# Chunk loop outside, product loop inside, in the projection jobs of a two-layer diffusion backbone

## Chip, cores and metric

One core of one Trainium2 chip runs the whole program. The metric is the device time of one execution in microseconds. The kernel before takes 2644.59 us (median of 3 runs, 2643.29 to 2647.23).

## What is computed

Two layers work on 1024 latent tokens and 256 context tokens with 1024 channels. In each layer a modulated input `u` goes through one wide input projection. Its columns feed grouped-query attention, a short convolution, a conformer convolution, SiLU gates and three merge gates. The three branch outputs are projected to 1024 channels, merged by the gates, projected once more and normalised. In short:

```python
u_lat = h_lat * (1.0 + scale[:, None, :]) + shift[:, None, :]
p_lat = _split_proj(u_lat @ w_in[l])
...
br_a = (o_attn * jax.nn.silu(z_a)) @ w_pa
br_b = (s_b * _depthwise_conv(s_c * s_h, w_sc) * jax.nn.silu(z_s)) @ w_ps
br_c = (hc * jax.nn.silu(z_c)) @ w_pc + b_pc
merged = jax.nn.sigmoid(g_a) * br_a + jax.nn.sigmoid(g_b) * br_b + jax.nn.sigmoid(g_c) * br_c
return merged @ w_o
```

The last layer needs only the keys and values of the context, so most of its work runs over 1024 tokens and not 1280.

## The kernel before

**Three products for one.** Every projection is a matrix product in float32, made of three products in the type fp32r: high part of the weights times high part of the input (`w_hi`, `hi`), low part of the weights times high part of the input (`w_lo`, `hi`), and high part of the weights times low part of the input (`w_hi`, `lo`). GpSimd makes the two parts of each weight tile (L692, L694); ScalarE and VectorE make those of the inputs.

**Jobs.** A projection job (`job`) makes 128 output channels for all tokens of its group. It runs over the tiles of 128 input channels, `k` = 0 to 7 (0 to 3 for the branch projections, called M jobs below), and each such step calls `products`. The tokens are cut into chunks of at most 512, each of which adds up in a PSUM bank of its own: 1280 tokens are chunks of 512, 512 and 256; 1024 tokens two of 512; 768 tokens one of 512 and one of 256; 512 tokens one chunk. In `products` (matmul on L830) the outer loop `a` runs over the three products and the inner one over the chunks. So a step of 1280 tokens is nine matmuls: `w_hi` against three chunks, `w_lo` against three, `w_hi` against three. Two slots of three banks each take turns, one for the job at work and one for the job whose result is being read.

**Steps by width.** In layer 0 there are 48 steps of 1280 tokens in the first six jobs, 256 in the 32 jobs from the attention gate to the last conformer gate (job numbers 30 to 61 of the layer), and 96 in the 24 M jobs; layer 1 adds 8 in its value job. That makes 408 steps with three chunks. Layer 1 has 376 steps with two chunks of 512 (24, 256 and 96). 72 steps have 768 tokens (64 in the output projection of layer 0, 8 in the first job of layer 1). The other jobs have one chunk: the output projection's first group in layer 0 and both groups in layer 1.

**Waits.** A job waits ahead of its first matmul for its slot, and ahead of steps 0 and K/2 for the halves of its weight tile; a hook (`before_k`) may wait, or put a transpose or a statistics matmul (L910) ahead of a step. Inside a step there is no wait. The job's last matmul raises the semaphore that its readers wait for.

**Another loop that makes the same three products.** The merge-gate projections run in slices between the matmuls of attention (`gate_matmul`, L1018), and ahead of layer 1. There one chunk at a time is done: its 24 matmuls (8 tiles of input channels, and for each `w_hi`, `w_lo`, `w_hi`) follow one another into the same bank.

TensorE also does scores (L1059), turns probabilities (L1070), multiplies them with the values (L1083), and sums the modulation (L915, L925).

In the profile a weight load has a row of its own, as PEld.

Of the kernel before, what the change touches and what calls it, by code (L numbers as in the profile page):

```python
# [84 lines left out]
def chunks(n):  # L85
    return [(c, min(512, n - c)) for c in range(0, n, 512)]
# [11 lines left out]
def group(l, g):  # L98

    return (0, GRP) if g == 0 else (GRP, TL[l] - GRP)  # L100
# [220 lines left out]
def build(nc, hT_in, cvec, wmod0, wmod, w8, w4, vecs, gains, rope, ident_in, outT):  # L321
    with ExitStack() as ctx:
# [79 lines left out]
        def split_of(n):  # L402

            l, i = tile_of(n)
            j = (i - I_OUT) % KD
            if l == DEPTH - 1 and i >= I_OUT and j < len(keep):
                return okh[j], okl[j]
            return wh[n % 2], wl[n % 2]
# [411 lines left out]
        def _(pe):  # L820
            mmul = nc.tensor.matmul

            def products(n, T, k, hi, lo, first, last, which=(0, 1, 2), c0=0, s0=0):

                at = SLOT[n % 2] + s0
                w_hi, w_lo = split_of(n)
                for a in which:
                    w, x = ((w_hi, hi), (w_lo, hi), (w_hi, lo))[a]
                    for c, m in chunks(T):
                        ins = mmul(PS[:, at + c:at + c + m], w[:, k * P:(k + 1) * P], x[:, k, c0 + c:c0 + c + m],  # L830
                                   start=(first and a == 0), stop=(last and a == 2))
                return ins

            def job(n, T, hi, lo, before_k=None, c0=0):
                K = wide(tile_of(n)[1]) // P
                par = n % 2
                if jobs_of(n) > 1:
                    pe.wait_ge(sfree[par], jobs_of(n) - 1)
                for k in range(K):
                    if k % (K // 2) == 0 and not is_kept(n):  # L840
                        pe.wait_ge(wsplit[par], n // 2 * 2 + k // (K // 2) + 1)
                    if before_k is not None:
                        before_k(k)
                    ins = products(n, T, k, hi, lo, k == 0, k == K - 1, c0=c0)
                ins.then_inc(mm[par], 1)

            def first_jobs():

                def high(n, k):
                    if k % 4 == 0:  # L850
                        pe.wait_ge(wsplit[n], k // 4 + 1)
                    pe.wait_ge(s_ufp, k + 1)
                    products(n, TALL, k, Uh, Ul, k == 0, False, (0, 1))

                def low(n, k):
                    pe.wait_ge(s_u, k + 1)
                    return products(n, TALL, k, Uh, Ul, False, k == KD - 1, (2,))
# [95 lines left out]
            for l in range(DEPTH):  # L953
                j0 = J0[l]
                T = TL[l]
# [237 lines left out]
                c0, w = group(l, 0)  # L1193
# [16 lines left out]
                c0, w = group(l, 1)  # L1210
# [1013 lines left out]
```

## Time and profile before

| | |
|---|---|
| Median of 3 runs | 2644.59 us |
| Span of the profiled execution | 2640.3 us |
| Difference between the two | 4.3 us |
| TensorE busy | 2601.4 us, 99% |
| Weight loads busy | 2153.6 us, 82% |
| VectorE, ScalarE, GpSimd busy | 67%, 32%, 39% |
| Share of the chain that ended last, TensorE | 93% |
| of it L830 and L1018 | 52% and 22% |

The span runs from the first to the last instruction. The ends of matmuls are modelled, and a matmul's duration overlaps with that of the next; what a matmul takes of TensorE's time is read from the distance between two starts, or from a long piece of the chain divided by its matmuls. A few records of matmuls can be missing.

### The profile page before, as it was taken

Reading aid. Unit: us, or ns where it says so; the run is one execution under the profiler, and the core shown is the slowest. Engines: PE = TensorE matmul, PEld = TensorE weight load, DVE = VectorE, ACT = ScalarE, POOL = GpSimd, SP = SyncE. Lnnn points to the kernel's source line nnn. Section 1 sums busy time; section 2 is a strip of 40 time slices with the busy share of each in tenths; the row PEclk is TensorE's granted clock in tenths of the full one; section 3 lists DMA queues with packets and bytes.
Section 4 is the critical chain, followed back from the end, with each engine's and each line's share of the span. In section 5 each row is a group of like instructions: output and inputs, shape, how many; then the busy total and the mean of one; then the engine's idle time right before and its main releaser. Section 6 shows DMA issues by size and latency. Waiting matters only on the chain.

```text
span 2640.3 us, 32561 instructions
## 1 busy us (share of the span) xinstructions
PE 2601.4 (99%) x13236; PEld 2153.6 (82%) x13236; DVE 1762.6 (67%) x1849; ACT 856.2 (32%) x1272; POOL 1025.4 (39%) x883
## 2 busy tenths in 40 slices
PE   7999999999999999999999999999999999999997
PEld 5888888888887888888888788888888888887776
DVE  4756666665119988946657865777773399875756
ACT  3334444444100000035323433555552000006314
POOL 3732121212244334334576772211224455553560
PEclk9999999999999999999999999999999999999999
DMA  6011111111265111124343512111112211113442
GB/s 275 33 66 43 48 51 40 43 48 51 84 211 198 33 40 36 37 90 150 132 144 126 190 44 72 39 43 36 42 47 80 80 48 48 48 56 132 138 130 88
DMA packets 75748, 220.48 MB, mean 84 GB/s; under 512 B 8528, under 2 KB 13904, under 8 KB 74576
## 3 DMA queue, kind: packets, MB, share of 16 engines
q1 hardware_dynamic: 55008, 181.95, 20.2%
q10 hardware_dynamic: 20592, 36.46, 3.7%
q8 instruction: 105, 1.72, 0.3%
q14 instruction: 43, 0.35, 0.0%
HBM read 173.29 MB, written 45.09 MB: 83 GB/s over the span
## 4 chain that ended last, share of the span: by engine, by line
PE 93%; DVE 3%; POOL 1%; ACT 1%; issue 1%; DMA 1%; ACTq 0%; SPq 0%; DVEq 0%; POOLq 0%
PE PS L830 52%; PE PS L1018 22%; PE PS L1059 6%; PE PS L1083 6%; PE PS L1070 5%; POOL wl L694 1%; PE PS L925 1%; PE PS L910 1%; DVE e L1970 1%; PE PS L904 0%; POOL wh L692 0%; DMA vec<-vecs 0%; PE PS L1046 0%; ACT Z L1655 0%; DVE Z L2090 0%
## 5 line engine op out<-in xcount | busy, mean ns | idle before, releaser
L692 POOL CAST wh<-wraw 128x512 fp32r<-128x512 f32 (+1 forms) x394 | 329.7, 837 | 936.4 <-PE PS L830 586.8
L694 POOL TENSOR_TENSOR wl<-wraw,wh 128x512 fp32r<-128x512 f32 (+1 forms) x394 | 569.1, 1444 | 31.6
L1905 DVE SCALAR_TENSOR_TENSOR cv<-hc,vec,cv 128x1024 f32<-128x1024 f32 x360 | 436.1, 1238 | 8.7
L830 PE MATMUL PS<-Uh,wh 128*128 128x512 f32 (+1 forms) x1536 | 427.1, 374 | 6.8 <-ACT Uh L1277 5.6
L830 PE MATMUL PS<-Uh,wl 128*128 128x512 f32 (+1 forms) x1536 | 420.8, 370 | 0.0
L830 PE MATMUL PS<-Ul,wh 128*128 128x512 f32 (+1 forms) x1536 | 418.8, 370 | 0.0
L1870 DVE TENSOR_TENSOR PTl<-PS,PTh 128x512 fp32r<-128x512 f32 x328 | 226.9, 692 | 242.6 <-ACT PTh L1396 241.2
L1018 PE MATMUL PS<-Uh,wh 128*128 128x512 f32 (+1 forms) x960 | 357.7, 373 | 4.1 <-ACT stgP L1583 2.5
L1018 PE MATMUL PS<-Uh,wl 128*128 128x512 f32 (+1 forms) x960 | 357.4, 372 | 0.0
L1018 PE MATMUL PS<-Ul,wh 128*128 128x512 f32 (+1 forms) x960 | 357.3, 372 | 0.0
L1396 ACT ACTIVATE PTh<-PS 128x512 fp32r<-128x512 f32 x328 | 196.6, 599 | 433.7 <-PE PS L1070 432.2
L830 PEld LDWEIGHTS PS<-Uh,wh 128*128 128x128 f32 x1536 | 266.8, 189 | 63.7 <-issue 10.8
L830 PEld LDWEIGHTS PS<-Ul,wh 128*128 128x128 f32 x1536 | 266.4, 188 | 53.6 <-issue 1.2
L830 PEld LDWEIGHTS PS<-Uh,wl 128*128 128x128 f32 x1536 | 267.2, 189 | 52.5
L769 POOL CAST qT<-qT 64x1024 fp32r<-64x1024 f32 x36 | 37.9, 1053 | 507.0 <-DVE qT L1823 507.0
L1832 DVE TENSOR_REDUCE nm<-PS 128x1 f32<-128x1280 f32 (+1 forms) x144 | 195.7, 1364 | 37.2 <-PE PS L1059 35.7
L1018 PEld LDWEIGHTS PS<-Uh,wh 128*128 128x128 f32 x960 | 180.6, 188 | 40.7 <-POOL wl L694 4.3
L1018 PEld LDWEIGHTS PS<-Ul,wh 128*128 128x128 f32 x960 | 180.7, 188 | 34.5
L1018 PEld LDWEIGHTS PS<-Uh,wl 128*128 128x128 f32 x960 | 180.7, 188 | 34.1
L1070 PE MATMUL PS<-ident,Pr 128*128 128x128 f32 x1312 | 196.4, 272 | 1.3 <-issue 0.7
L1070 PEld LDWEIGHTS PS<-ident,Pr 128*128 128x128 f32 x1312 | 162.0, 140 | 41.5 <-issue 2.1
L1059 PE MATMUL PS<-kT,qT 128*128 128x512 f32 (+1 forms) x800 | 184.8, 366 | 0.7 <-ACT Pr L1373 0.2
(171 smaller groups left out, 3567.2 us busy)
## 6 DMA issues: line engine op xcount, KB each, us to landing
wraw<-w SPq DMA_DIRECT2D x156, 512.0 KB, 3.5
graw<-stg ACTq DMA_DIRECT2D x88, 256.0 KB, 2.0
wmB<-wmod SPq DMA_DIRECT2D x32, 512.0 KB, 6.7
e<-graw SPq DMA_DIRECT2D x24, 640.0 KB, 3.9
wraw<-w SPq DMA_DIRECT2D x48, 256.0 KB, 4.1
e<-graw SPq DMA_DIRECT2D x24, 512.0 KB, 3.6
wmA<-wmod SPq DMA_DIRECT2D x8, 1024.0 KB, 17.2
hL<-hT_in SPq DMA_DIRECT2D x8, 640.0 KB, 19.7
```

The source lines that it names most:

```text
L692: nc.gpsimd.tensor_copy(hi[:, s], wraw[par][:, s]).then_inc(whi[par], 1)
L694: nc.gpsimd.tensor_tensor(lo[:, s], wraw[par][:, s], hi[:, s].bitcast(F32), ALU.subtract).then_inc(wsplit[par], 1)
L769: nc.gpsimd.tensor_copy(qT[un % 2][HD:P], qT[un % 2][0:HD].bitcast(F32)).then_inc(s_qd, 1)
L830: ins = mmul(PS[:, at + c:at + c + m], w[:, k * P:(k + 1) * P], x[:, k, c0 + c:c0 + c + m], start=(first and a == 0), stop=(last and a == 2))
L1018: ins = mmul(PS[:, FB[x % 2]:FB[x % 2] + m], w[n % 2][:, k * P:(k + 1) * P], u[:, k, c:c + m], start=(r == 0), stop=(r == 23))
L1059: ins = mmul(PS[:, s0 + c:s0 + c + m], qT[un % 2][:, a, h * P:(h + 1) * P], kT[:, g, k0 * P + c:k0 * P + c + m], start=(a == 0), stop=(a = ...
L1070: ins = nc.tensor.transpose(PS[:, PT0[bank] + h * P:PT0[bank] + (h + 1) * P], Pr[:, un % 2, h, kt * P:(kt + 1) * P], ident[:])
L1083: ins = mmul(PS[:, O0:O0 + 512], Vt[:, k0 + kt, g, :], x[b][:], start=(kt == 0 and a == 0), stop=(kt == nk - 1 and a == 1))
L1396: fn(PTh[(sb + step) % 3][:], PS[:, PT0[bank]:PT0[bank] + 512], ACT.Copy).then_inc(pt_hi[bank], 1)
L1832: nc.vector.reduce_max(nm[:, m:m + 1], PS[:, s0:s0 + nk * P], AX_X, negate=True).then_inc(s_nm, 1)
L1870: tt(PTl[b][:], PS[:, PT0[bank]:PT0[bank] + 512], PTh[b][:].bitcast(F32), ALU.subtract).then_inc(pt_free[bank], 1)
L1905: ins = stt(cv[:, i, c0:c0 + n], hc[:, i, CPAD * who + c0 + tap:CPAD * who + c0 + tap + n], vec[:, l, wt:wt + 1], cv[:, i, c0:c0 + n], ALU ...
```

## The change

The two loops of `products` change places. The same matmuls are issued, with the same operands and flags; their order within one step is another.

```diff
-                for a in which:
-                    w, x = ((w_hi, hi), (w_lo, hi), (w_hi, lo))[a]
-                    for c, m in chunks(T):
+                for c, m in chunks(T):
+                    for a in which:
+                        w, x = ((w_hi, hi), (w_lo, hi), (w_hi, lo))[a]
                         ins = mmul(PS[:, at + c:at + c + m], w[:, k * P:(k + 1) * P], x[:, k, c0 + c:c0 + c + m],
                                    start=(first and a == 0), stop=(last and a == 2))
```

With 1280 tokens a step is then `w_hi`, `w_lo`, `w_hi` against the first chunk, the same against the second, and the same against the third.

## Rows read from the trace of the kernel before

**Rows 1.** The page: engines, granted clock in tenths, chain by engine and line.
```profile
PE 2601.4 (99%) x13236; PEld 2153.6 (82%) x13236; DVE 1762.6 (67%) x1849; ACT 856.2 (32%) x1272; POOL 1025.4 (39%) x883
PEclk9999999999999999999999999999999999999999
PE 93%; DVE 3%; POOL 1%; ACT 1%; issue 1%; DMA 1%; ACTq 0%; SPq 0%; DVEq 0%; POOLq 0%
```
**Rows 2.** Groups by line: name, shapes, count, busy us, mean ns, idle before.
```profile
L830 PEld LDWEIGHTS PS<-Uh,wh 128*128 128x128 f32 x1536 | 266.8, 189 | 63.7 <-issue 10.8 <-ACT Uh L1277 2.8
L830 PE MATMUL PS<-Uh,wh 128*128 128x512 f32 x1216 | 389.4, 399 | 6.8 <-ACT Uh L1277 5.6 <-issue 1.3
L830 PE MATMUL PS<-Uh,wh 128*128 128x256 f32 x320 | 89.7, 280 | 0.0
```
**Rows 3.** Chain in time order, layer 0: start us, length us, line, matmuls.
```profile
699.04 70.24 PE PS L830 x360
...
787.60 13.77 PE PS L830 x72
...
882.81 263.40 PE PS L830 x1378
...
1147.70 0.86 PE PS L910 x2
...
1275.90 53.93 PE PS L830 x281
```
**Rows 4.** Timeline of TensorE at 714 us, start us, length us: three chunks.
```profile
714.88 0.74 PE L830 MATMUL PS<-Uh,wh 128*128 128x512 f32 x3
715.45 0.74 PE L830 MATMUL PS<-Uh,wl 128*128 128x512 f32 x3
...
718.37 0.75 PE L830 MATMUL PS<-Uh,wh 128*128 128x512 f32 x3
```
**Rows 5.** Timeline of TensorE at 900 us, the same form of step.
```profile
900.43 0.73 PE L830 MATMUL PS<-Uh,wl 128*128 128x512 f32 x3
...
903.30 0.73 PE L830 MATMUL PS<-Uh,wh 128*128 128x512 f32 x3
```
**Rows 6.** Chain, layer 1: gate chunks of 512, jobs of two chunks, M jobs.
```profile
1607.63 5.58 PE PS L1018 x24
...
2030.65 348.81 PE PS L830 x1500
...
2425.29 56.02 PE PS L830 x240
```
**Rows 7.** Timeline of TensorE: a gate chunk of 256 and the matmul after it.
```profile
680.53 0.28 PE L1018 MATMUL PS<-Uh,wh 128*128 128x256 f32 x1
680.65 0.28 PE L1018 MATMUL PS<-Uh,wl 128*128 128x256 f32 x1
...
683.37 0.39 PE L1018 MATMUL PS<-Uh,wh 128*128 128x512 f32 x1
```
**Rows 8.** Timeline of TensorE in the output projection, 768 tokens, two chunks.
```profile
1381.86 0.51 PE L830 MATMUL PS<-Mh,wl 128*128 128x512 f32 x2
...
1387.47 0.52 PE L830 MATMUL PS<-Ml,wh 128*128 128x512 f32 x2
```
**Rows 9.** Timeline of TensorE in layer 1's output projection, one chunk, kept weights.
```profile
2544.62 0.39 PE L830 MATMUL PS<-Mh,okh 128*128 128x512 f32 x1
...
2546.66 0.39 PE L830 MATMUL PS<-Mh,okh 128*128 128x512 f32 x1
```
**Rows 10.** Timeline at 1500 us: matmuls and weight loads side by side.
```profile
1500.45 0.39 PE L830 MATMUL PS<-Uh,wh 128*128 128x512 f32 x1
1500.45 0.19 PEld L830 LDWEIGHTS PS<-Uh,wl 128*128 128x128 f32 x1
1500.68 0.39 PE L830 MATMUL PS<-Uh,wl 128*128 128x512 f32 x1
```

## Prediction

> **What bounds the kernel now.** First the page: TensorE is busy for 99% of the span, its granted clock is in the highest tenth in all 40 slices, and 93% of the chain that ended last is TensorE [rows 1]. L830, which the change touches, is the largest part of it. So time moves only if the pace of TensorE's matmuls moves. Then the groups by line: L830 issues as many weight loads as matmuls (1536 loads for the 1216 + 320 matmuls of one product) [rows 2]; the chunks of one weight tile do not share a load now. Last the timeline and the pieces of the chain, for the distance between starts, which is the pace. A load starts with the matmul before its own and takes 0.19 us, while the next matmul starts 0.23 us later [rows 10]: it is covered.
>
> The pace shows something that no wait explains: layer 0's step of nine matmuls has two speeds. Between 699.04 and 769.28 us, 360 matmuls (40 steps) take 70.24 us, 1.756 us a step with the start [rows 3]; inside, six groups of three take 718.37 - 714.88 = 3.49 us, 0.582 us a group [rows 4]. Later five groups take 903.30 - 900.43 = 2.87 us, 0.574 us a group [rows 5], and the 154 steps from 882.81 to 1147.70 us take 264.89 us, 1.720 us each [rows 3]. The matmuls, operands and code are the same; the stretch changes its speed after an interruption and keeps it. The slow speed is 1.750 us a step (three groups of 0.583; the row at 699.04 has its start-up in it), the fast one 1.720. Fast are the 202 steps from 787.60 to 1147.70 and the 32 steps of the last eight M jobs, whose 281 matmuls on the chain from 1275.90 take 53.93 us, 1.727 us for nine [rows 3]. So 234 of the 408 three-chunk steps are fast and 174 slow. Why is not in the profile; I call it a locked pace, since it stays once it is there.
>
> **The change part by part.** *Instructions, waits, queues.* Nothing is added or removed: the same matmuls and loads per step, no wait within a step, no DMA, no other engine touched. The first matmul of a step uses the same weights and chunk, and the last is the same instruction (third product, last chunk), so slot, weight and job semaphores fall at the same places in the order. Cost: nothing, on every engine but TensorE.
>
> *Which bank follows which.* Before, successive matmuls go to different banks; after, three in a row add into one. The gate chunks do this 24 times in a row: 5.58 / 24 = 232.5 ns each [rows 6], against 348.81 / 1500 = 232.5 ns in layer 1's jobs, where banks alternate [rows 6]. Cost: zero.
>
> *Which weights follow which.* Before, a weight tile is used two or three times in a row; after, it changes at nearly every matmul. The gate chunks change it at every one, for the same 232.5 ns. Cost: zero in layer 1: 376 steps of 6 x 232.5 ns before and after. The Trainium skill ("TensorE: Matmul & The Clock Gate", Step-by-step: what each phase is for) speaks against this change: weights should be loaded once and used by several matmuls. By its load figure, some 107 ns for 128 columns, the 4 more changes of a three-chunk step and 2 more of a two-chunk step (408 x 4 + 448 x 2 = 2528) would cost an estimated 270 us if nothing hid them. The rows disagree with the premise: every matmul has its load already, and it is hidden.
>
> *Narrow chunks side by side.* Before, the 256-wide matmul of a group stands between two of 512; after, three of 256 follow each other, with less time to cover a load of 0.19 us. The gate chunk of 256 is the row for it: 24 matmuls from 680.53 to 683.37 us, 2.84 us, 118.3 ns each [rows 7]; gate chunks elsewhere run to 118.9. In 768-token steps, where 256 stands between 512s, 16 pairs take 1387.47 - 1381.86 = 5.61 us, 350.6 ns a pair [rows 8], and 232.5 + 118.5 = 351 ns. So nothing for the 72 steps of that kind.
>
> *The pace of a three-chunk step.* No row has six matmuls of 512 and then three of 256 with changing weights. From the gate rows it is 6 x 232.5 + 3 x 118.6 = 1751 ns. The bounds: 1720 ns if the locked pace holds in the new order, and 1757 ns by the slowest long row in the three-product streams, 56.02 / 240 = 233.4 ns [rows 6]. I take 1751, since the gate rows have the new order but for the width changes. The locked pace appears with changing weights too, in layer 1's output projection, nine matmuls in 2546.66 - 2544.62 = 2.04 us, 226.7 ns [rows 9], but those weights lie in other buffers; the gate chunks, with the buffers of the jobs, do not show it.
>
> *Sum.* 234 steps lose 1751 - 1720 = 31 ns: +7.3 us. 174 steps lose 1 ns: +0.2 us. Layer 1, the 72 narrow steps and one-chunk jobs: 0. That is 2640.3 + 7.5 = 2647.8 us of span, and with the 4.3 us around it 2652.1 us, 0.28% more than the median.
>
> **The rivals.** *The fast share stays (not slower).* If the locked pace depends on the mix of widths in a step and the place where a stretch restarts, and not on the order, about 234 steps stay at 1.720 us and nothing moves: 2644.6 us. For it: the same code has both paces, and restarts decide. Against it: runs of 512s with the jobs' weight buffers never show it. It decides from the point where more than about 70 of 408 steps are locked: below that the loss is above 5.3 us. A change that does nothing measurable ends here too.
>
> *More is locked (faster).* If the new order falls into the fast pace at all 408 steps, the 174 slow ones gain 30 ns: -5.2 us, 2639.4 us. If layer 1's 376 two-chunk steps locked too, at 226.7 and not 232.5 ns, that is 376 x 6 x 5.8 ns = 13 us more, 2626 us. For it: the kept weights lock at once in a stream of one chunk. Against it: 1500 matmuls in a row of layer 1 without it, and all gate chunks.
>
> *Slower still.* If changing weights and the same bank cost a little after all in layer 1's jobs, 233.4 ns as in its M jobs [rows 6] and not 232.5, 376 x 6 x 0.9 ns = 2.0 us come on top; with layer 0's 1757 ns (408 x 6 ns = 2.4 us) the end is near 2656.5 us. The skill's rule on repeated use of weights would end on this side too; the equal counts and the gate pace leave it almost no chance of its own (0.01 of the 0.10 here).
>
> **How the numbers follow.** About 0.2% (5.3 us) is what a measurement of this kernel can tell from no change. Forecast (gate pace everywhere): 0.46, of which 0.40 lands beyond +5.3 us and 0.06 within, where part of the steps lock. Fast share stays: 0.31, all within. More is locked: 0.13, 0.11 of it faster by over 5.3 us, 0.02 within. Slower still: 0.10, slower. Together faster 0.11, same 0.39, slower 0.50. The range reaches down to the case where all of layer 0 and little of layer 1 is locked, 2638 us, and up to the slowest pace, 2657 us.
>
> **What would show it.** In the changed kernel's trace: from 787 to 1147 us of now, steps of 1.75 us and not 1.72, so that the stretch from job 36 to the conformer's mean grows by about 6 us; the last eight M jobs of layer 0 by 1 us; the same span for attention and for layer 1's jobs (232.5 ns a matmul); as many loads as matmuls; no new wait of TensorE. Wrong would be: a locked pace over long stretches of layer 0 (distance of starts 226 to 230 and 117 ns, with little scatter), any change of pace in layer 1, or a stretch in which matmuls of 256 stand over 119 ns apart.

## The result, and the profile after

The changed kernel takes 2649.97 us (median of 11 runs, 2648.73 to 2653.59) against 2644.83 us for the kernel before in the same comparison (median of 11, 2642.88 to 2647.23). The ratio is 1.0021, with a 95% interval of 1.0013 to 1.0030: slower, by about the 0.2% that a measurement can just tell from no change. The forecast was about 2652 us within 2638 to 2657. The profiled execution's span went from 2640.3 to 2647.4 us; 2647.8 had been worked out.

The page after: as many matmuls and loads as before, TensorE as busy, the same clock.

```profile
span 2647.4 us, 32561 instructions
PE 2608.0 (99%) x13236; PEld 2155.8 (81%) x13236; DVE 1762.7 (67%) x1849; ACT 855.4 (32%) x1272; POOL 1023.5 (39%) x883
PEclk9999999999999999999999999999999999999999
PE 93%; DVE 3%; POOL 1%; ACT 1%; issue 1%; DMA 1%; ACTq 0%; SPq 0%; DVEq 0%; POOLq 0%
```

The chain after, in order of time (start us, length us, line, matmuls), the pieces that answer to [rows 3] and [rows 6]:

```profile
697.01 70.37 PE PS L830 x360
...
785.62 14.07 PE PS L830 x72
...
882.44 271.03 PE PS L830 x1386
1153.47 0.86 PE PS L910 x2
...
1187.66 149.20 PE PS L830 x765
...
2038.08 348.80 PE PS L830 x1500
...
2432.57 56.02 PE PS L830 x240
```

The 154 steps (1386 matmuls) ahead of the conformer's mean take 271.03 us, 1.760 us each, where they took 264.89 in the profile of before. Single jobs there go from 13.77 to 14.07 us. Layer 1 has not moved: 348.80 against 348.81 us for 1500 matmuls, 56.02 against 56.02 for 240. The same two long pieces of layer 0 before, the 154 steps and the M jobs:

```profile
882.81 264.89 PE PS L830 x1386
...
1181.75 148.08 PE PS L830 x765
```

Where the span went, by the chain's starts:

| Stretch | before, us | after, us | difference |
|---|---|---|---|
| start to the attention gate's first job | 699.04 | 697.01 | -2.0 |
| from there to the start of the 154 steps | 183.77 | 185.43 | +1.7 |
| the 154 steps, to the conformer's mean | 264.89 | 271.03 | +6.1 |
| mean to the end of the M jobs of layer 0 | 182.13 | 183.39 | +1.3 |
| the rest | 1310.5 | 1310.5 | 0.1 |

The first line is no gain of the change: in four executions of the two kernels that point stands at 699.04 and 698.63 us (before), 697.01 and 699.18 us (after). The timeline after, one step of layer 0 (start us, length us):

```profile
899.87 0.40 PE L830 MATMUL PS<-Uh,wh 128*128 128x512 f32 x1
900.11 0.39 PE L830 MATMUL PS<-Uh,wl 128*128 128x512 f32 x1
...
901.03 0.40 PE L830 MATMUL PS<-Ul,wh 128*128 128x512 f32 x1
901.27 0.28 PE L830 MATMUL PS<-Uh,wh 128*128 128x256 f32 x1
901.39 0.28 PE L830 MATMUL PS<-Uh,wl 128*128 128x256 f32 x1
901.51 0.28 PE L830 MATMUL PS<-Ul,wh 128*128 128x256 f32 x1
901.63 0.40 PE L830 MATMUL PS<-Uh,wh 128*128 128x512 f32 x1
```

Six matmuls of 512 take 901.27 - 899.87 = 1.40 us and three of 256 take 0.36 us. The first and the last of the six take 0.24 us each (900.11 - 899.87 and 901.27 - 901.03). Over all 154 steps, these two take 240 and 241 ns, the four between them 230.6 ns on average, and the narrow ones 120, 118.6 and 118.4 ns. No wait stands in a step.

### The profile page after: what moved, and what is told of

Read it like the earlier page. It is cut to its first block, busy times and chain, and to the rows that moved or that the text cites. A ratio compares the mean times of both kernels' runs of the same rounds, so it can differ in the third digit from the quotient of the medians.

```text
span 2647.4 us, 32561 instructions
## 1 busy us (share of the span) xinstructions
PE 2608.0 (99%) x13236; PEld 2155.8 (81%) x13236; DVE 1762.7 (67%) x1849; ACT 855.4 (32%) x1272; POOL 1023.5 (39%) x883
## 4 chain that ended last, share of the span: by engine, by line
PE 93%; DVE 3%; POOL 1%; ACT 1%; issue 1%; DMA 1%; ACTq 0%; SPq 0%; DVEq 0%; POOLq 0%
PE PS L830 52%; PE PS L1018 22%; PE PS L1059 6%; PE PS L1083 6%; PE PS L1070 5%; POOL wl L694 1%; PE PS L925 1%; PE PS L910 1%; DVE e L1970 1%; PE PS L904 0%; POOL wh L692 0%; DMA vec<-vecs 0%; PE PS L1046 0%; ACT Z L1655 0%; DVE Z L2090 0%
## 5 line engine op out<-in xcount | busy, mean ns | idle before, releaser
L692 POOL CAST wh<-wraw 128x512 fp32r<-128x512 f32 (+1 forms) x394 | 322.1, 817 | 945.9 <-PE PS L830 603.9
L694 POOL TENSOR_TENSOR wl<-wraw,wh 128x512 fp32r<-128x512 f32 (+1 forms) x394 | 575.0, 1459 | 31.6
L830 PE MATMUL PS<-Uh,wh 128*128 128x512 f32 (+1 forms) x1536 | 577.5, 376 | 7.6 <-ACT Uh L1277 6.3
L830 PE MATMUL PS<-Uh,wl 128*128 128x512 f32 (+1 forms) x1536 | 570.0, 372 | 0.0
L830 PE MATMUL PS<-Ul,wh 128*128 128x512 f32 (+1 forms) x1536 | 564.8, 372 | 0.0
L1870 DVE TENSOR_TENSOR PTl<-PS,PTh 128x512 fp32r<-128x512 f32 x328 | 226.8, 691 | 242.9 <-ACT PTh L1396 241.5
L1018 PE MATMUL PS<-Uh,wh 128*128 128x512 f32 (+1 forms) x960 | 357.6, 372 | 4.1 <-ACT stgP L1583 2.5
L1018 PE MATMUL PS<-Uh,wl 128*128 128x512 f32 (+1 forms) x960 | 357.4, 372 | 0.0
L1018 PE MATMUL PS<-Ul,wh 128*128 128x512 f32 (+1 forms) x960 | 357.3, 372 | 0.0
L830 PEld LDWEIGHTS PS<-Uh,wh 128*128 128x128 f32 x1536 | 290.5, 189 | 66.8 <-issue 9.9
L830 PEld LDWEIGHTS PS<-Uh,wl 128*128 128x128 f32 x1536 | 290.1, 189 | 54.8 <-issue 1.0
L830 PEld LDWEIGHTS PS<-Ul,wh 128*128 128x128 f32 x1536 | 287.7, 188 | 55.4 <-issue 1.2
L1018 PEld LDWEIGHTS PS<-Uh,wh 128*128 128x128 f32 x960 | 180.6, 188 | 40.6 <-POOL wl L694 4.3
L1018 PEld LDWEIGHTS PS<-Ul,wh 128*128 128x128 f32 x960 | 180.6, 188 | 34.6
L1018 PEld LDWEIGHTS PS<-Uh,wl 128*128 128x128 f32 x960 | 180.6, 188 | 34.2
```

The costliest lines, as they stand in the source:

```text
L692: nc.gpsimd.tensor_copy(hi[:, s], wraw[par][:, s]).then_inc(whi[par], 1)
L694: nc.gpsimd.tensor_tensor(lo[:, s], wraw[par][:, s], hi[:, s].bitcast(F32), ALU.subtract).then_inc(wsplit[par], 1)
L1018: ins = mmul(PS[:, FB[x % 2]:FB[x % 2] + m], w[n % 2][:, k * P:(k + 1) * P], u[:, k, c:c + m], start=(r == 0), stop=(r == 23))
L1870: tt(PTl[b][:], PS[:, PT0[bank]:PT0[bank] + 512], PTh[b][:].bitcast(F32), ALU.subtract).then_inc(pt_free[bank], 1)
```

## The experiments

**What in the new order costs: weights, banks or widths.** Three theories. Widths: the sequence of 512s and 256s sets the pace. Weights: a weight tile that changes at each matmul costs. Banks: three adds in a row into one bank cost. The first kernel changes the weights at every matmul of a step and leaves the order of banks and widths:

```diff
-                for a in which:
-                    w, x = ((w_hi, hi), (w_lo, hi), (w_hi, lo))[a]
-                    for c, m in chunks(T):
+                for r in range(len(which)):
+                    for i, (c, m) in enumerate(chunks(T)):
+                        w, x = wx[which[(r + i) % len(which)]]
...
-                                   start=(first and a == 0), stop=(last and a == 2))
+                                   start=(first and r == 0), stop=(last and r == len(which) - 1))
```

> Banks and widths follow one another as before (512, 512, 256), but the weight tile changes at every matmul of a step (the product index moves on with each chunk). If the order of widths sets the pace: the 154 steps ahead of the conformer's mean stay at 1.720 us, the span stays near 2640 us. If the change of weights costs: they go to 1.75 to 1.76 us, and the span to 2646 to 2650 us.

Measured: 2645.44 us, ratio 0.9998 (0.9989 to 1.0008). The chain has the pace of the kernel before, to the last digit (264.89 us); the timeline shows the new order of weights.

```profile
882.26 264.89 PE PS L831 x1386
...
900.45 0.39 PE L831 MATMUL PS<-Ul,wh 128*128 128x512 f32 x1
900.68 0.39 PE L831 MATMUL PS<-Uh,wh 128*128 128x512 f32 x1
900.91 0.28 PE L831 MATMUL PS<-Uh,wl 128*128 128x256 f32 x1
```

The second keeps product outer for the two wide chunks and puts only the three narrow matmuls together:

```diff
+                todo = [(a, cm) for a in which for cm in cs[:2]] + [(a, cm) for cm in cs[2:] for a in which]
+                for a, (c, m) in todo:
...
```

> Only the 256-wide chunk is taken out of the product loop: per step six matmuls of 512 with banks alternating and weights used twice, then three of 256. Steps of two chunks are as before. If the order of widths sets the pace: steps of 1.75 to 1.76 us as with the change, span 2646 to 2650 us. If changing weights or adding three times into one bank costs: six of the nine matmuls stay as before, so at most a third of the change's loss is seen, steps of 1.720 to 1.733 us and a span of at most 2643 us.

Measured: 2651.81 us, ratio 1.0023 (1.0013 to 1.0033). The 154 steps:

```profile
884.64 271.04 PE PS L832 x1386
...
900.31 0.63 PE L832 MATMUL PS<-Uh,wh 128*128 128x512 f32 x2
900.78 0.62 PE L832 MATMUL PS<-Uh,wl 128*128 128x512 f32 x2
901.24 0.64 PE L832 MATMUL PS<-Ul,wh 128*128 128x512 f32 x2
901.71 0.28 PE L832 MATMUL PS<-Uh,wh 128*128 128x256 f32 x1
```

271.04 us, as with the whole change, although each weight tile still serves two wide matmuls in a row and their banks alternate. The three narrow matmuls do change their weights and share a bank here, but so do the 24 of a narrow gate chunk, at 118.3 ns [rows 7]. So the widths theory stands: with the buffers where they are, what costs is six 512s and three 256s in place of 512, 512, 256. Why the wide matmuls next to narrow ones take longer is not shown.

**How stable the paces are.** Both kernels were profiled once more, unchanged, and one kernel interrupts two stretches of the kernel before:

```diff
+                if n in (I_ZA, I_M + 3):
+                    for m in range(4):
+                        nc.tensor.transpose(PS[:, SLOT[par] + m * P:SLOT[par] + (m + 1) * P], ident[:], ident[:])
```

> The kernel before once more. If the pace of a stretch repeats: the 154 steps ahead of the conformer's mean take 264.9 us again (1.720 us a step). If it is drawn anew in each execution: 268 us (1.740, seen twice in kernels with these loops) or 269.5 us (1.750).

> The changed kernel once more. If its pace repeats: the 154 steps ahead of the conformer's mean take 271.0 us again (1.760 us a step); otherwise 269 to 270 us.

> The loops of the kernel before; four extra transposes of the identity stand ahead of the job of the attention gate in layer 0 (at 699 us) and ahead of the fourth M job (at 1187 us), into the job's own slot, which the job then overwrites. Four transposes of the modulation stand ahead of the stretch that runs at 1.720 us a step. If the restart of a stretch chooses between the two paces: the 40 steps from 699 us go from 1.756 to 1.720 us and the 53 steps of M jobs from about 1.750 to 1.720 us, together -3 us, less 0.9 us for the transposes. If the pace belongs to the place in the program (which buffers, which inputs, what other engines do): both stretches stay at 1.75 us, +0.9 us.

The chain of the three, in that order:

```profile
698.63 70.25 PE PS L830 x360
...
883.40 267.98 PE PS L830 x1386
```

```profile
699.18 70.37 PE PS L830 x360
...
884.60 271.04 PE PS L830 x1386
```

```profile
696.81 69.61 PE PS L830 x360
...
881.01 267.98 PE PS L830 x1386
```

The new order's 271.0 us repeats. The old order's pace does not: the same kernel ran its 154 steps in 264.89 us in one execution and in 267.98 us (1.740 us a step) in another. With the interruption the 40 steps ahead of the first modulation sums go from 70.25 to 69.61 us, so a restart can choose; but they went to 1.740, not to 1.720, and the M jobs after the second interruption stayed slow:

```profile
1202.39 0.74 PE L830 MATMUL PS<-Yh,wh 128*128 128x512 f32 x3
...
1204.14 0.74 PE L830 MATMUL PS<-Yh,wh 128*128 128x512 f32 x3
```

Those are three groups in 1.75 us. The time, 2645.31 us, ratio 1.0003 (0.9994 to 1.0013), did not move. The expectation of -3 us, less 0.9 for the transposes, was a miss. The two single executions took 2646.63 us (before) and 2653.72 us (after).

The traces say two things more. The three paces are not averages: by the starts, 152 of the 153 steps that follow one another take 1720 ns in the kernel before, 152 take 1740 ns when it runs again, and all 153 take 1760 ns with the new order. And whether the old order's pace is drawn in each execution is open. With the weights 128 bytes off the inputs (see the next part) it was profiled six times: 1.720 us in the kernel before and in the one with changing weights, 1.740 in the repeat, in the interrupted kernel and in two kernels below. Those four ran on one chip and the one with changing weights on another, so the chip is a rival that the runs do not exclude. The median of the kernel before was 2645.67 us on the chip of the changing weights (18 runs) and 2644.78 us on the other (25 runs), which gives no sign of a chip that always keeps 1.720: that would save 3.1 us in the 154 steps alone.

**Where the weights lie.** The kept weights of layer 1's output projection ran at 226.7 ns [rows 9], with the same loop structure as the gate chunks. Their tiles begin at the same remainder by 256 bytes as the inputs, by the offsets of the kernel's buffers; the ordinary weight tiles begin 128 bytes off it. So the ordinary tiles were moved, with each order of loops:

```diff
-        rW = region(6 * D * 4)
+        rW = region(6 * D * 4 + 640) + 640
```

> Loops as in the kernel before; the region of the weight tiles is moved up by 640 bytes, so that a weight tile's address has the same remainder by 4096 as that of the kept weights of layer 1's output projection, which run at 226.7 ns a matmul. If the place of the weights against the inputs sets the pace: matmuls of 512 go from 232.5 to 226.7 ns in the jobs of layer 1 (376 x 6 x 5.8 ns = 13 us) and in the gate chunks (2304 x 5.8 ns = 13 us), the slow steps of layer 0 to 1.720 us (5 us): span 2609 to 2616 us. If it does not: span 2638 to 2648 us.

> The changed loops with the weight tiles moved in the same way by 640 bytes. If the place of the weights sets the pace, the order of the loops no longer matters: the same span as the kernel before with moved weights, within 3 us. If the order of widths alone sets it: 2645 to 2650 us.

Measured: 2634.17 us, ratio 0.9959 (0.9944 to 0.9974) with the old order, and 2627.40 us, ratio 0.9935 (0.9919 to 0.9952) with the new one. The chain, old order and then new:

```profile
881.91 271.03 PE PS L830 x1386
...
2035.11 340.27 PE PS L830 x1500
```

```profile
878.26 267.95 PE PS L830 x1386
...
1603.99 5.47 PE PS L1018 x24
...
2026.05 340.27 PE PS L830 x1500
```

Layer 1's jobs went to 340.27 / 1500 = 226.8 ns in both, the gate chunks ahead of layer 1 from 5.58 to 5.47 us. The place counts, as expected; but the sum for the old order (span 2609 to 2616 us) was a miss at 2633.3 us, mostly since layer 0's steps did not go to 1.720 us: the old order runs them at 1.760 at this place, and the new one at 1.740. The gate chunks fell short too: the stretch of layer 0's attention with its gate slices shrank by 2.8 us only (from 535.2 to 532.3 us between the chain's starts), where 13 us had been worked out for all gate chunks. The expectation that order no longer matters fell with it: at this place the new order is the better one, by 6.8 us. Four more kernels vary the place (the lines that each puts in, side by side):

```diff
+        rW = region(6 * D * 4 + 256) + 256      # new order, and old order
+        rW = region(6 * D * 4 + 384) + 384      # new order
+        base = [(nc.sbuf_base + 31) // 32 * 32 + 128]      # all buffers, old order
```

> The changed loops with the weight tiles moved up by 256 bytes, not 640. If the remainder of the weights' address by 512 against that of the inputs sets the pace, this place is neither the old one nor that of the kept weights, and the pace of 512s in layer 1 is a third value, between 226.7 and 234 ns. If any move would do, 226.7 ns and a time near 2627 us.

> The loops of the kernel before with the weight tiles moved by 256 bytes. Layer 1's two-chunk jobs as in the changed loops with the same move, since order does not matter in a run of 512s; layer 0's three-chunk steps differ from those of the changed loops with the same move by up to 40 ns either way, as they did at the two places run so far.

> The changed loops with the weight tiles moved up by 384 bytes: the fourth remainder by 512 in steps of 128. If only the remainder that equals that of the inputs gives 226.7 ns, layer 1 stays at 229 to 234 ns and the time at 2635 to 2652 us; if the place hardly matters, near 2627 us.

> The loops of the kernel before, all buffers (inputs and weights alike) moved up by 128 bytes. The weights then lie at a multiple of 256 plus 128, as in the two fast places, but the inputs have moved with them, so that the difference between the two is the old one. If the weights' own remainder by 256 sets the pace: 226.7 ns a matmul in layer 1 and a time of 2620 to 2636 us. If the difference between weights and inputs sets it: 232.4 ns and 2640 to 2650 us.

A last one has the new order at 384 bytes, with the narrow chunk between the wide ones:

```diff
+                todo = [(a, cm) for cm in cs[:1] + cs[2:] + cs[1:2] for a in which]
...
```

> Weight tiles moved by 384 bytes (the fastest place so far, 2626 us) and the chunks outside, with the narrow chunk between the two wide ones: 512 three times, 256 three times, 512 three times. Runs of 512 stay six long across the border of two steps, so if only the sequence of widths counts the step stays at 1.740 us and the time within 2 us of 2626 us; if the position in the step counts too, it moves by up to 408 x 20 ns = 8 us.

| Weights moved by | Weights against inputs, remainder by 256 | Order | 154 steps, us | 1500 matmuls of layer 1, us | Median, us | Ratio (interval) |
|---|---|---|---|---|---|---|
| 0 | 128 | old | 264.89, 267.98 | 348.81, 348.80 | 2644.83 | 1 |
| 0 | 128 | new | 271.03, 271.04 | 348.80, 348.80 | 2649.97 | 1.0021 (1.0013 to 1.0030) |
| 256 | 128 | old | 267.98 | 348.81 | 2645.22 | 1.0001 (0.9992 to 1.0010) |
| 256 | 128 | new | 271.03 | 348.81 | 2652.07 | 1.0027 (1.0018 to 1.0037) |
| 128, all buffers | 128 | old | 267.98 | 348.81 | 2645.60 | 0.9999 (0.9989 to 1.0009) |
| 640 | 0 | old | 271.03 | 340.27 | 2634.17 | 0.9959 (0.9944 to 0.9974) |
| 640 | 0 | new | 267.95 | 340.27 | 2627.40 | 0.9935 (0.9919 to 0.9952) |
| 384 | 0 | new | 267.95 | 340.28 | 2626.30 | 0.9931 (0.9916 to 0.9946) |
| 384 | 0 | new, narrow in the middle | 267.97 | 340.28 | 2627.08 | 0.9929 (0.9912 to 0.9947) |

Two rows decide it. With all buffers moved by 128 the weights lie at the remainder of the fast places, but the inputs moved along, and layer 1 stays at 348.81 us; with the weights moved by 384 against the inputs it drops (the small constants that lie behind the weights moved along, but these matmuls do not read them):

```profile
883.10 267.98 PE PS L830 x1386
...
2034.37 348.81 PE PS L830 x1500
```

```profile
876.92 267.95 PE PS L830 x1386
...
2024.78 340.28 PE PS L830 x1500
```

So it is the distance between weights and inputs that counts, by its remainder by 256, in the steps of 128 that were run, and not the weights' address alone. Other buffers that keep their place, such as those of VectorE and ScalarE, have moved against the weights as the inputs have; that the inputs are what matters rests on this, that the matmuls read them. The move by 256 changed nothing, which the expectation of a third value missed; that by 384 gave the fast pace although only 640 makes the remainder by 512 equal, so the remainder by 512 is out. By the starts between 2100 and 2300 us, the matmuls of layer 1 are 226 or 227 ns apart throughout with the weights moved by 384, and in the kernel before they scatter from 228 to 241 ns. The narrow chunk in the middle kept the step at 1.740 us, as expected from runs of six 512s. The version with the weights moved by 384 bytes and the changed loops beats both kernels, by 18.5 us against the kernel before (2626.30 against 2644.78 us in its own comparison).

## Why the prediction was right

- **What bounds it, and that nothing but TensorE's pace could move: right.** The counts on the page are the same, and the rest of the span after layer 0's M jobs is 1310.5 us in both.
- **Loads, banks and weights cost nothing: right, and shown.** Layer 1, where bank and weight order changed in 376 steps, has 348.80 against 348.81 us. Weights that change at each matmul left layer 0 at 264.89 us. That weights should be loaded once for several matmuls is not borne out as a price here: there is one load per matmul in either order.
- **Narrow chunks side by side are covered: right, at the edge.** They stand 119.0 ns apart on average in the 154 steps (120, 118.6 and 118.4), where over 119 had been named as a sign of being wrong.
- **The pace of a three-chunk step: right in kind, mis-sized.** The gate rows gave 1.751 us; the 154 steps show 1.760, 3 ns above the upper bound (1.757). The rows of a pure 512 stream do not hold what the six 512s take between narrow ones: the two at the ends take 240 and 241 ns, and not 232.5, which the four between them, at 230.6, make up only in part. So the stretch from 787 us of before to the conformer's mean grew by 7.75 us (360.10 to 367.85), where about 6 were forecast.
- **The size of the sum: met by a fair part of chance.** With the 234 steps that were taken as fast, the forecast of +7.5 us met +7.1 in the profile: the 154 steps lost 6.1 us where 4.8 were worked out (154 x 31 ns), the other fast stretches and slow steps 2.9 where 2.7 were, and the start was 2.0 us shorter.
- **The "4.3 us around it": not what it was taken for.** It sets the median of three runs against the span of another execution. In nearly all executions on record with both numbers (141 of 143) the time is 1.7 to 2.2 us above the execution's own span, 1.8 in the middle. So the span of 2640.3 us belongs to an execution of about 2642.1 us by this estimate, below the fastest of the eleven runs (2642.88), and the sum put the loss of a fast execution on top of an ordinary one. From median to median the loss is 5.1 us, and not 7.5.
- **The rival "fast share stays": fell, but its ground was half right.** The old order's fast pace does not belong to the code: it was 1.720 us in the execution on which the sum rests and 1.740 when the kernel ran again. The new order does not share in this; with the weights 128 bytes off the inputs it was 1.760 each time. Had the second execution been the base, the 154 steps would have lost 3.1 us. That the measured median moved by 5.1 us and not by 7.5 fits such a mixture, though how often each pace comes was not measured.
- **The rivals "more is locked" and "slower still": fell.** No stretch of layer 0 reached 1.720 us with the new order; layer 1 kept 232.5 ns.
- **"Those weights lie in other buffers": the aside that mattered most.** It was given as a reason to leave [rows 9] aside; moving the weights brought layer 1's jobs from 232.5 to 226.8 ns, the pace of those rows.

What stays open is the mechanism: why the distance by 256 bytes sets the spacing, what lengthens the 512s beside narrow chunks, and what picks 1.720 or 1.740 us in an execution. In the traces at either place the load of L830 takes 0.19 us of the 0.23 us between two matmuls. The Trainium skill ("TensorE: Matmul & The Clock Gate", Step-by-step: what each phase is for) says that loading the next weights takes no read bandwidth from the running matmul, by two separate ports. No run here looks at the ports. The runs show that where the weights lie changes the matmuls' spacing by 5.7 ns (348.81 - 340.27 = 8.54 us over 1500); whether the two reads get in each other's way, or something else does, is not shown.

## What to carry to other kernels

Where TensorE is busy to the end, the order of equal matmuls need not be free: here a stream settled into paces from 1.720 to 1.760 us for nine matmuls, and the order of widths and the buffers' places had a part in which. Before tuning that order, look at the spacing of long uniform streams, and if two streams of the same width differ, compare the places of their buffers: here 384 bytes of padding under the changed loops ended 18.5 us below the kernel before, where the loop order by itself had cost 5.1 us. A forecast that rests on a pace in one execution needs a second execution of the same kernel, and the span that it starts from needs the time of that same execution beside it.

## What the runs showed of the hardware that was not expected

- In layer 1's long streams 512-wide fp32r matmuls follow each other 226.8 ns apart where the weights' address has the inputs' remainder by 256, and 232.5 ns where it is 128 off; gate chunks that stand uninterrupted go from 5.58 to 5.47 us for 24.
- One and the same stream of 512, 512, 256 ran at 1.720, 1.740 and 1.750 us for nine matmuls in executions of the kernel before. The first two hold to the nanosecond in 152 of 153 steps; the last is the mean of steps from 1.746 to 1.755.
- The better order of the loops depends on the place: new against old is 271.03 to 264.89 or 267.98 us for 154 steps at the old place, and 267.95 to 271.03 us at the moved one.
